# Paged attention of the samples moved from a stage of its own in between the first expert gathers

### What does this kernel compute?

```python
lat_past = cache_kv_latent[l][page_table].reshape(DEC_BATCH, n_pages * PAGE_SIZE, KV_LORA)   # 8 x 2048 x 256
kr_past = cache_k_rope[l][page_table].reshape(DEC_BATCH, n_pages * PAGE_SIZE, QK_ROPE)       # 8 x 2048 x 32
...
s_past = (jnp.einsum('bthc,bkc->bhtk', q_lat, lat_past)
          + jnp.einsum('bthr,bkr->bhtk', q_rope, kr_past)).astype(jnp.float32) * scale
...
p = jax.nn.softmax(jnp.concatenate([s_past, s_new], axis=-1), axis=-1).astype(c_kv.dtype)
o_lat = (jnp.einsum('bhtk,bkc->bthc', p[..., :P], lat_past)
         + jnp.einsum('bhtk,bkc->bthc', p[..., P:], c_kv))
return jnp.einsum('bthc,chd->bthd', o_lat, w_uv)
...
h = x + merge_branches(pool_y, mla_o, mem_o, gates, lp)      # part(0), part(1) in the kernel
...
a = jax.nn.gelu(jnp.einsum('cd,ckd->ck', hc, peer_u[ic]), approximate=False)   # U gathers
return jnp.einsum('ck,ckd->cd', gc * a, peer_v[ic])                            # V gathers
```

### What does the change do?

The page steps leave the first half. They become units of the background of the expert stage, ahead of `part(1)`. GpSimd fetches pages by indirect gathers: one gather brings four pages of one sample as 128 rows of 4 KB (a partition holds four consecutive positions), plus one for the rotary parts, 128 rows of 512 bytes. Each of the 8 steps has four such pairs, each behind two U gathers; V0 begins behind all of U0, U1 and the pages. In this front the U gathers use 8 buffers of the ring and the pages 8. Scores are formed for one sample at a time as its pages are transposed; the eviction is by ScalarE, through two PSUM banks. `part(1)` and its weight loads start behind the pages.

```diff
+STEPS = 2 * PAGES // PGRP
+FRONT = 4 * STEPS + 2 * QW
+
+
 def gather_order():
 
-    out = [("u", 0, e) for e in range(QW)]
-    for n in range(1, QUARTERS):
+    out, early = [], [("u", n, e) for n in range(2) for e in range(QW)]
+    for s in range(STEPS):
+        for j in range(4):
+            out += early[8 * s + 2 * j:8 * s + 2 * j + 2] + [("p", s, j)]
+    out += [("v", 0, e) for e in range(QW)]
...
+        if s >= FRONT:
+            out.append((s - FRONT) % RING)
+        elif kind == "p":
+            out.append(6 + 4 * (n % 2) + e)
+        else:
+            out.append(EARLY_SLOTS[seen % 8])
+            seen += 1
...
+def page_stages():
+
+    out = []
+    for s in range(STEPS + 1):
+        if s < STEPS:
+            out += [("turn", s, 0), ("turn", s, 1)]
+        if s >= 1:
+            out += [("values", s - 1, 0), ("gather", s - 1, 0)]
+            if s % 4 == 0:
+                out.append(("out", s - 1, 0))
+        if s < STEPS:
+            out += [("turn", s, 2), ("turn", s, 3), ("rope", s, 0), ("probs", s, 0)]
+    return out + [("up", 0, 0), ("back", 0, 0)]
...
-    ticks = [4 + 3 * h for h in range(2 * MERGE)]
-    ticks += [152 + 4 * r for r in range(12)]
-    ticks += [202 + 3 * t for t in range(3)]
-    ticks += [214 + 4 * t for t in range(3)]
-    ticks += [232 + 7 * j for j in range(QJ + 2)]
+    ticks = []
+    for what, s, j in PAGE_STAGES:
+        last = PLACE["p", s, 3]
+        after = {"turn": PLACE["p", s, j] + 1, "rope": last + 2, "probs": last + 4, "values": last + 8, "gather": last + 9,
+                 "out": last + 10, "up": FRONT + 12, "back": FRONT + 14}[what] - LAG
+        ticks.append(max([after] + ticks[-1:]))
+    t0 = FRONT + 16
+    ticks += [t0 + 3 * h for h in range(2 * MERGE)]
...
+        ring += [at(123, [D]), at(183, [D])]
...
-
-            def load_pages(s):
-
-                i, a, g = s % 3, s // 4, s % 4
-                if s == 2:
+            for b in range(NB):
+                if b == 0:
                     sp.wait_ge(pool_mm, 2 * PG)
                     sp.wait_ge(pool_d, PG)
-                if s >= 3:
...
-            sp.wait_ge(ld_gain, 16 * 13)
-            for s in range(STEPS):
-                load_pages(s)
-
-            for b in range(NB):
-                if b == 0:
-                    sp.wait_ge(pv_mm, 6)
-                elif b == 2:
-                    sp.wait_ge(ps_mm, STEPS)
                 elif b >= 4:
...
+            sp.wait_ge(sc_mm, QJ)
+            sp.dma_start(wuvs[:], w_uv[0].rearrange("(k p) h e -> p k (h e)", p=P)).then_inc(ld_w, 16)
+            sp.wait_ge(sot_ev, 1)
+            sp.wait_ge(u_free, u_count(1, QW - 1))
             for m in range(MPAIRS):
                 load_merge(1, m)
+                if m == 1:
+                    sp.dma_start(gfin[:], final_norm.rearrange("(a d) -> a d", a=1).to_broadcast([P, D])).then_inc(
...
-            for s in range(STEPS):
-                i, a, g = s % 3, s // 4, s % 4
-                if s == 2:
-                    pool.wait_ge(pool_mm, 2 * PG)
-                    pool.wait_ge(pool_d, PG)
-                if s >= 3:
-                    pool.wait_ge(pv_mm, s - 2)
-                for j in range(2, 4):
-                    for k in range(PGRP):
-                        n = (4 * a + j) * PAGES + g * PGRP + k
-                        page = pool.value_load(pagetab[0:1, n:n + 1], min_val=0, max_val=cache_kr.shape[1] - 1)
-                        pool.dma_start(lat[i][:, j, k],
-                                       cache_lat[0][DynSlice(page, 1)].rearrange("a p c -> (a p) c")).then_inc(
-                            land[i], 16)
-                        pool.dma_start(rop[i][:, k, ROPE * j:ROPE * (j + 1)],
-                                       cache_kr[0][DynSlice(page, 1)].rearrange("a p c -> (a p) c")).then_inc(
-                            land[i], 16)
+            lat_rows = cache_lat[0].rearrange("n (c r) d -> (n c) (r d)", c=CHUNK)
+            rope_rows = cache_kr[0].rearrange("n (c r) d -> (n c) (r d)", c=CHUNK)
 
             def gather(s, table, ix):
-                pool.indirect_dma_start(out=ring[s % RING], out_offset=None, in_=table[0],
-                                        in_offset=IndirectOffsetOnAxis(ap=ix, axis=0)).then_inc(land[s % RING], 16)
+                pool.indirect_dma_start(out=ring[SLOT[s]], out_offset=None, in_=table,
+                                        in_offset=IndirectOffsetOnAxis(ap=ix, axis=0)).then_inc(land[SLOT[s]], 16)
 
             for s, (kind, n, e) in enumerate(ORDER):
                 if s == 0:
                     pool.wait_ge(stored, 16 * 3)
-                if s >= RING:
-                    was, pn, pe = ORDER[s - RING]
+                    pool.wait_ge(st_pool, 16 * (NB + 1))
+                    pool.wait_ge(page_ids, 4)
+                if LAST_USER[s] >= 0:
+                    was, pn, pe = ORDER[LAST_USER[s]]
                     if was == "u":
                         pool.wait_ge(u_free, u_count(pn, pe))
+                    elif was == "v":
+                        pool.wait_ge(v_free, v_quads(pn, pe))
                     else:
-                        pool.wait_ge(v_free, v_quads(pn, pe))
+                        pool.wait_ge(pv_mm, pn + 1)
                 if kind == "u":
                     if e == 0:
                         pool.wait_ge(id_next, n + 1)
-                    gather(s, peer_u, idU[:, n % 2, e:e + 1])
-                else:
+                    gather(s, peer_u[0], idU[:, n % 2, e:e + 1])
+                elif kind == "v":
                     if e == 0:
                         pool.wait_ge(idv_done, n + 1)
                     c = QW // 4 * (e % 4) + e // 4
-                    gather(s, peer_v, idV[:, n % 3, c:c + 1])
+                    gather(s, peer_v[0], idV[:, n % 3, c:c + 1])
+                else:
+                    if n == 0 and e == 0:
+                        pool.wait_ge(pq_mm, QJ)
+                    if n >= 2 and e == 0:
+                        pool.wait_ge(rp_ev, n - 1)
+                    ix = pidx[:, 4 * (n // 4) + e, n % 4:n % 4 + 1]
+                    gather(s, lat_rows, ix)
+                    pool.indirect_dma_start(out=rop[:, n % 2, e], out_offset=None, in_=rope_rows,
+                                            in_offset=IndirectOffsetOnAxis(ap=ix, axis=0)).then_inc(ld_rope[n % 2], 16)
...
-            pe.wait_ge(pool_ev, 2 * PG)
-            for s in range(STEPS):
-                page_turns(s, 0, 5)
-                if s >= 1:
-                    page_probs(s - 1)
-                page_turns(s, 5, 9)
-                if s >= 1:
-                    page_values(s - 1)
-                page_scores(s)
-                if s == 4:
-                    page_out(0)
-
             def prompt_kv(n):
 
...
-                    pe.wait_ge(pq_ev, QJ)
-                    pe.wait_ge(sc_ev, QJ)
+                    pe.wait_ge(sot_ev, 1)
...
+            def pages():
+
+                pe.wait_ge(pq_ev, QJ)
+                pe.wait_ge(sc_ev, QJ)
+
+                def free_bank(key):
+                    n = TURN[key]
+                    if n >= 2:
+                        pe.wait_ge(pt_ev, n - 1)
+                    return 4 + n % 2
+
+                def page_turn(s, u):
+                    src = ring[SLOT[PLACE["p", s, u // 2]]]
+                    b = free_bank(("turn", s, u))
+                    for r in range(ROWS):
+                        c = r * KL + (u % 2) * P
+                        last = turn(bank[:, b, r * P:(r + 1) * P], src[:, c:c + P], P)
+                    last.then_inc(pt_mm, 1)
+
+                def page_scores(s, j):
+                    pe.wait_ge(pt_ev, TURN["turn", s, 2 * j + 1] + 1)
+                    if j == 0 and s >= 1:
+                        pe.wait_ge(ps_exp, s)
+                    for c in range(2):
+                        last = pe.matmul(bank[32 * j:32 * j + 32, 6], qlat[:, c, 4 * (s // 4) + j].rearrange("p h t -> p (h t)"),
+                                         latT[:, (2 * j + c) % 4], start=(c == 0), stop=False)
+                    last.then_inc(pj_mm, 1)
+
+                for what, s, j in PAGE_STAGES:
+                    a, g = s // 4, s % 4
+                    if what == "turn":
+                        at_slot = PLACE["p", s, j]
+                        pe.wait_ge(land[SLOT[at_slot]], 16 * USES[at_slot])
+                        for c in range(2):
+                            page_turn(s, 2 * j + c)
+                        if j >= 1:
+                            page_scores(s, j - 1)
+                    elif what == "rope":
+                        pe.wait_ge(rp_ev, s + 1)
+                        b = free_bank(("rope", s, 0))
+                        for r in range(ROWS):
+                            last = turn(bank[:, b, r * P:(r + 1) * P], rop_j[:, r], P)
+                        last.then_inc(pt_mm, 1)
+                        page_scores(s, 3)
```

(224 more changed lines are left out.)

274 lines of the change are left out of this document (81 added, 193 removed).

### What does the profiler show before the change?

The page is one execution under the profiler, slowest core; times in us unless marked ns, Lnnn a source line. Parts: engine busy times, 40 slices in busy tenths (PEclk is TensorE's granted clock), DMA queues, the critical chain, the costliest instruction groups (busy, mean ns, idle before and its releaser), DMA issues.

```text
span 2245.3 us, 22203 instructions
## 1 busy us (share of the span) xinstructions
PE 1303.1 (58%) x6922; PEld 789.3 (35%) x6922; DVE 1207.0 (54%) x2862; ACT 405.6 (18%) x1228; POOL 1104.1 (49%) x1225
## 2 busy tenths in 40 slices
PE   7997777999987677675375531341241241241158
PEld 5875544778876545442243300000000000000012
DVE  2104324521128947475758659659659659659610
ACT  2213223530023111112121211011011011011010
POOL 0004520000004645555666777777777777777763
PEclk9998989999989888897787875665665675665669
DMA  6223644025538998999899999999999999999995
GB/s 211 76 68 106 167 149 132 1 87 159 157 104 315 395 397 329 399 373 404 310 403 403 409 409 409 408 406 407 403 405 404 403 407 408 404 400 409 409 398 201
DMA packets 269164, 687.35 MB, mean 306 GB/s; under 512 B 36039, under 2 KB 119912, under 8 KB 269039
## 3 DMA queue, kind: packets, MB, share of 16 engines
q0 software_dynamic: 161792, 579.94, 66.1%
q1 hardware_dynamic: 107255, 106.00, 14.8%
HBM read 681.84 MB, written 4.18 MB: 306 GB/s over the span
## 4 chain that ended last, share of the span: by engine, by line
PE 34%; DMA 30%; POOL 17%; issue 9%; DVE 4%; SPq 4%; ACT 1%; DVEq 0%; ACTq 0%; POOLq 0%
PE bank L669 22%; POOL arena L638 17%; DMA arena<-in_peer_v_dram,arena 17%; DMA arena<-in_peer_u_dram,arena 9%; PE bank L1147 8%; DMA arena<-in_w_pool_out_dram 3%; PE bank L665 2%; DVE arena L1867 1%; SPq L513 1%; SPq L509 1%; SPq L510 1%; PE bank L1011 1%; DMA arena<-in_cache_mem_v_dram 0%; ACT arena L1178 0%; ACT arena L1182 0%
## 5 line engine op out<-in xcount | busy, mean ns | idle before, releaser
L1147 PE MATMUL bank<-arena 128*32 128x512 f32 x2176 | 400.7, 791 | 796.3 <-DMA arena<-in_peer_v_dram,arena 796.3
L638 POOL DMA_INDIRECT arena<-in_peer_u_dram,arena x544 | 511.8, 941 | 622.6 <-DVE arena L1851 436.4
L1867 DVE CUSTOM_DVE_ANT_0 arena<-arena,bank 128x1024 f32<-128x1024 f32 x544 | 657.7, 1221 | 280.8 <-DMA arena<-in_peer_u_dram,arena 263.5
L669 PE MATMUL bank<-arena 128*128 128x256 f32 (+7 forms) x2940 | 700.4, 396 | 70.6 <-DMA arena<-in_w_pool_out_dram 30.8
L638 POOL DMA_INDIRECT arena<-in_peer_v_dram,arena x544 | 521.7, 959 | 259.9 <-issue 127.3
L669 PEld LDWEIGHTS bank<-arena 128*128 128x128 f32 (+2 forms) x2940 | 540.8, 192 | 232.5 <-issue 55.2
L1147 PEld LDWEIGHTS bank<-arena 128*32 128x32 f32 x2176 | 91.3, 128 | 1080.7 <-issue 1077.1
L1178 ACT ACTIVATE arena<-bank 128x256 f32<-128x256 f32 (+12 forms) x321 | 124.8, 418 | 386.6 <-PE bank L669 149.3
L665 PE MATMUL bank<-arena 128*128 128x128 f32 (+4 forms) x766 | 117.7, 300 | 58.8 <-DMA arena<-in_cache_k_rope_dram 18.4
L630 POOL DMA_DIRECT2D arena<-in_cache_kv_latent_dram x64 | 34.6, 541 | 227.6 <-issue 227.6
L1178 ACT ACTIVATE arena<-arena 32x8 f32<-32x8 f32 x544 | 115.8, 213 | 161.9 <-DVE arena L1851 89.3
(11 more groups left out here) (142 smaller groups left out, 796.4 us busy)
## 6 DMA issues: line engine op xcount, KB each, us to landing
arena<-in_w_in_dram SPq DMA_DIRECT2D x30, 1024.0 KB, 6.9
arena<-in_w_peer_q_dram SPq DMA_DIRECT2D x16, 1024.0 KB, 11.4
arena<-in_peer_u_dram,arena POOLq DMA_INDIRECT x544, 10.7
arena<-in_peer_v_dram,arena POOLq DMA_INDIRECT x544, 11.0
arena<-in_cache_kv_latent_dram POOLq DMA_DIRECT2D x64, 128.0 KB, 2.4
arena<-in_cache_kv_latent_dram SPq DMA_DIRECT2D x64, 128.0 KB, 2.2
arena<-in_w_o_dram SPq DMA_DIRECT2D x8, 1024.0 KB, 7.2
arena<-in_cache_mem_k_dram SPq DMA_DIRECT2D x8, 512.0 KB, 4.0
```

Source lines behind the costliest of these rows:

```text
L638: pool.indirect_dma_start(out=ring[s % RING], out_offset=None, in_=table[0], in_offset=IndirectOffsetOnAxis(ap=ix, axis=0)).then_inc(land[ ...
L669: last = pe.matmul(dst, lhs(k), rhs(k), start=(k == 0), stop=(k == n - 1))
L1147: last = pe.matmul(bank[rows_out, c], zw[:, n % 2, QW // 4 * j + m], ring[at_slot[j] % RING][:, c * 512:(c + 1) * 512], start=(first and m ...
L1867: dve.tensor_tensor_reduce(ring[s % RING], ring[s % RING], h_dot, 1.0, 0.0, ALU.mult, ALU.add, act_a[:, n % 2, k:k + 1]).then_inc(u_free, 1)
```

### What were the times without the change?

| | |
|---|---|
| median of 3 runs | 2248.46 us (2243.48 to 2248.62) |
| profiled execution: time, span | 2247.06 us, 2245.3 us |
| granted TensorE clock, mean | 0.79 of full speed |
| busy share: PE, PE loads, DVE, ACT, POOL | 58%, 35%, 54%, 18%, 49% |
| HBM read, mean rate | 681.84 MB, 306 GB/s over the span |
| gathers of U and V | 544 and 544, queue 0 moved 579.94 MB |

### Did it help?

Change in run time: +0.91%.

The changed kernel takes 2271.06 us (median of 8 runs, 2262.53 to 2275.2) against 2249.69 us before (10 runs): a ratio of 1.0091, with a 95% interval of 1.0076 to 1.0106. It is slower by 0.9%, where 2227 us and "faster" had been forecast. The profiled execution spans 2273.3 us.

A forecast was written before the change was run, and what follows sets the result against it. TensorE's chain was taken to bound the kernel up to about 685 us, the DMA engines from the first U gather on. Sum: 2248 - 116 + 90 + 5 = 2227 us, range 2185 to 2272.

The forecast's parts named there:

- Removing the page stage: Ahead of the first U gather: page steps hold TensorE 113 us, some 5 us follow; first U gather about 116 us earlier.
- The front: U and page gathers before V0: 22 to 24 us a step, 185 us where U gathers took 95, giving back 90 us.
- The scores: TensorE's page scores, one sample at a time: up to four times the 1.9 us of four samples side by side.
- The merge that moves behind the front: Roughly 4 MB of part(1)'s weights travel later than before: another 10 us, half taken as hidden.
- smoother merging: In part(1)'s merge, moved later: assumed to hide half of the 10 us its weights cost.
- The rival: Page steps chain across engines with two steps of buffers: 28 us a step, front 225, whole 2267 us; slower given 0.24.

### Why was the prediction wrong?

The main cause of the slower kernel: the stretch ahead of the first V gather was not spare. The kernel before used it for the merge of the later tokens and the samples, `part(1)`, and the change puts the page attention in its place and the merge behind it. Doing nothing but that postponement in the old kernel, loads included and with the page stage left where it was, made it 26 us slower (2274.9 against 2249.2 us). In the changed kernel the merge costs so much behind the first V gather that all that was won ahead of it is lost: its bytes compete with the gathers there, and its units hold up VectorE's picking of the next experts, without which GpSimd cannot issue their U gathers. GpSimd waited 91.7 us for such row numbers, and 55.3 us before.

Step by step:

- **Removing the page stage brings the first U gather 116 us forward.** Right: 685.6 to 573.1 us, 112.5 us. (Its two parts, 113 and 5 us, add up to 118 and not 116.)
- **The front takes 185 us instead of 95, which gives back 90 us.** Right in size: 185.6 against 96.2 us, 89.4 us. GpSimd is busy for 121 us of it and spends another 36 us between issues; 14.1 us more pass ahead of the first page gather, which waits for the last matmuls of `part(0)`'s expert queries, a wait that the forecast did not have. The Trainium skill (Perfetto Trace Analysis, section What "DMA-bound" means) counts a solid track of the issuing engine as a DMA bound of its own kind. The trace agrees in part: with the gaps of 0.3 us between issues counted in, the track is 85% full, yet with 24 of the front's 128 issues removed (30 us) the front fell by 10 us only, to 175.6 us, and waits for TensorE to release page buffers took their place. The scores cost what was forecast: 1.9 us for one sample's pair of matmuls, as much as for four samples side by side before.
- **The merge that moves behind the front costs 10 us for its weights, half of it hidden by smoother merging: 5 us.** This is the step that failed. The stretch from the first V gather to the end grew by 51.1 us. The bytes were sized well: 379 GB/s x 1514.6 us are 574.0 MB, 4.7 MB more than the 569.3 MB before, and at 389 GB/s that is 12 us. The other 39 us are a lower rate, 379 GB/s where there were 389 over some 1500 us, and the forecast had no term for that. "Smoother merging" was the reverse of what happened. (The rates are rounded to 1 GB/s, so each part is good to about 2 us.)
- **The rival: 28 us a step and 2267 us.** The time came out near it by luck and not by its mechanism; a step took 23 us.

The terms as measured in the profiled runs: -112.5 + 89.4 + 51.1 = +28.0 us, which is 2273.3 less 2245.3.

Of the 39 us of lower rate, about half is one collision at the change-over. VectorE and TensorE each run the merge units at fixed places of their own streams. A first unit 16 places behind the start of V0 falls for TensorE behind the sixth of V0's eight groups of rows, and for VectorE into the picking of the experts whose U gathers come next (U2). In addition its weights were asked for only at 800 us. VectorE stood 36.7 us in that unit with the row numbers behind it, GpSimd issued nothing for 27.8 us, and the DMA engines ran at 243 GB/s from 800 to 840 us, where they had run at 398. Moving the units 24 places later and nothing else brought that slice to 395 GB/s and the kernel from 2271.1 to 2249.1 us, 22 us. In the profiled runs the lower rate fell from 39 to 19 us with it. In the old kernel with the merge postponed the same shift won 12 us (2274.9 to 2263.1), and releasing the weight loads alone 7 us (to 2268.1). With the loads released VectorE still stood 17.8 of 24.2 us in the first unit, so most of that wait is order. How much time order and weights cost each was not separated, since the shift also gives the weights time to land.

With the collision out of the way the changed kernel is level with the old one (ratio 1.000, 0.9991 to 1.001). Its terms are then -115.7 + 87.7 + 31.2 us: 12 us of the last are the bytes that no longer travel in the front, and 19 us are still a lower rate, 384 against 389 GB/s. Two waits of GpSimd come near these 19 us: it waits 61.6 us for row numbers of later quarters, 6.3 more than before, and 10.8 us for the last page values. In the old kernel with the merge postponed, the extra waits for row numbers were 27.6 us where it lost 26, 19.1 us where it lost 19 with the loads released, and 8.6 us where it lost 14 with the units shifted. These are readings of the traces; no run took the picking out from behind the merge units, so that the row numbers account for the rest is not shown.

### What carries over to other kernels?

Before work is moved into a stretch, ask what fills it now: the busy share of 0.72 on TensorE (69.6 of 96.2 us) ahead of the first V gather was mostly the merge, and its price behind that point belonged in the sum as its own term, with its bytes and its waits. When background units are moved along the streams of several in-order engines, look at where the first unit falls on each engine, and at what stands behind it there: VectorE met it 16 us before TensorE did, in front of the row numbers that GpSimd needed, and 24 places were worth 1%. When a profile puts a wait down to an engine, look in the kernel whether what it released was the last thing waited for. Removing one pacing resource is worth only the distance to the next: 30 us of issues gave 10 us.

### What did the runs show of the hardware?

An indirect gather of 128 rows of 512 bytes occupies GpSimd as long as one of 128 rows of 4 KB, 0.95 and 0.94 us, with 0.30 us to the next. GpSimd's timeline of the changed kernel:

```profile
594.55 0.94 POOL L668 DMA_INDIRECT arena<-in_cache_kv_latent_dram,arena  x1 [0.30 <-issue]
595.79 0.95 POOL L700 DMA_INDIRECT arena<-in_cache_k_rope_dram,arena  x1 [0.31 <-issue]
```

So the rotary parts, 2 of the 19 MB of page data, took half of the issues that the pages added.
